# Scores and key transposes in one matmul per head, weighted keys on VectorE

### What is the reference?

```python
b = jnp.cumsum(fc, axis=-1)
D = b[..., :, None] - b[..., None, :] + ic[..., None, :]
D = jnp.where(causal, D, NEG)
inter = b + m[..., None]
mt = jnp.maximum(inter, jnp.max(D, axis=-1))
S = jnp.einsum('bhtd,bhsd->bhts', qc, kc) * jnp.exp(D - mt[..., None])
w_inter = jnp.exp(inter - mt)
num = jnp.einsum('bhts,bhsd->bhtd', S, vc) + w_inter[..., None] * jnp.einsum('bhvk,bhtk->bhtv', C, qc)
den = jnp.sum(S, axis=-1) + w_inter * jnp.einsum('bhk,bhtk->bht', n, qc)
h = num / jnp.maximum(jnp.abs(den), jnp.exp(-mt))[..., None]
ws = jnp.exp(b[..., -1:] - b + ic - mL[..., None])
C_new = decay[..., None, None] * C + jnp.einsum('bhs,bhsv,bhsk->bhvk', ws, vc, kc)
n_new = decay[..., None] * n + jnp.einsum('bhs,bhsk->bhk', ws, kc)
```

### What was edited?

One matmul per head, with the keys stationary, now has 256 moving columns: an identity matrix, copied in front of `z`, and the queries. It yields the transposed keys and the scores side by side in banks 4 and 7. The transposes of keys on TensorE go, and so do ScalarE's four scaled copies; VectorE multiplies the keys by their weights in two operations after it has weighted the scores. The transposes of values move to bank 6 and ahead of the second fill, the scores' matmul takes one wait more (bank 7 read out), and `M_FILL` is cut in another way.

```diff
-M_FILL = ((2, 1, 1, 1), (2, 2, 1, 1), (2, 2, 1, 1), (2, 2, 1, 1), (2, 1, 0, 0))
+M_FILL = ((1, 1, 3), (2, 1, 3), (2, 1, 3), (2, 1, 3), (2, 1, 0))
...
-        z = place("z", [P, 4 * MH, T])
+        z_all = place("z", [P, P + 4 * MH * T])
+        z = z_all[:, P:].rearrange("p (n t) -> p n t", n=4 * MH)
...
+            pool.wait_ge(s_const, 16)
+            nc.gpsimd.tensor_copy(z_all[:, 0:P], ident).then_inc(s_idc, 1)
...
-                    A(vtok[0:r, :, 0:MD], psum[0:r, 7, :].rearrange("p (h d) -> p h d", h=MH), ACT.Copy).then_inc(s_vev, 1)
-
-                def weighted_keys(p):
-
-                    r = rows(p)
-                    act.wait_ge(s_tk, NP * l + p + 1)
-                    act.wait_ge(s_gtd, l + 1)
-                    for h in range(MH):
-                        ins = A(ktok[0:r, h], psum[0:r, 7, h * MD:(h + 1) * MD], ACT.Copy, scale=gT[0:r, p, 0, h:h + 1])
-                    ins.then_inc(s_kev, 1)
+                    A(vtok[0:r, :, 0:MD], psum[0:r, 6, :].rearrange("p (h d) -> p h d", h=MH), ACT.Copy).then_inc(s_vev, 1)
...
                     fill("m", p, 0)
-                    head_squares(p)
                     if p < NP - 1:
                         values(p + 1)
+                    head_squares(p)
                     fill("m", p, 1)
                     if p < NP - 1:
                         scores_exp(p + 1)
                     head_factor(p)
-                    if p < NP - 1:
-                        weighted_keys(p + 1)
                     fill("m", p, 2)
-                    fill("m", p, 3)
...
-                    V.tensor_tensor(sw[0:r, :, 0:r], ch(4, p)[0:r], eexp[0:r, :, 0:r], ALU.mult).then_inc(s_sw, 1)
+                    pairs = lambda buf: buf[0:r].rearrange("p (k h) t -> p k h t", k=2)[:, :, :, 0:r]
+                    scores = psum[0:r, 4:8:3, :].rearrange("p k (h b t) -> p k h b t", h=2, b=2)[:, :, :, 1, 0:r]
+                    V.tensor_tensor(pairs(sw), scores, pairs(eexp), ALU.mult).then_inc(s_sw, 1)
+                    if l or p:
+                        dve.wait_ge(s_u, NP * l + p)
+                    else:
+                        dve.wait_ge(s_kvo, 16 * 6)
+                    if p == 0:
+                        dve.wait_ge(s_gtd, l + 1)
+                    for k in range(2):
+                        keys = psum[0:r, (4, 7)[k], :].rearrange("p (h b d) -> p h b d", h=2, b=2)[:, :, 0, :]
+                        ins = V.tensor_tensor(ktok[0:r, 2 * k:2 * k + 2], keys, gT[0:r, p, 0, 2 * k:2 * k + 2].rearrange(
+                            "p (h o) -> p h o", o=1).to_broadcast([r, 2, MD]), ALU.mult)
+                    ins.then_inc(s_kev, 1)
...
                     if p:
                         pe.wait_ge(s_st, NP * l + p)
+                        pe.wait_ge(s_hx, MH * (NP * l + p))
                     for h in range(MH):
-                        ins = M(psum[0:r, 4, head(p, h)], z[:, h, cs], z[:, 4 + h, cs], start=True, stop=True)
+                        at = P + (4 + h) * T + p * P
+                        ident_and_query = z_all[:, 0:2 * at].rearrange("p (b c) -> p b c", b=2)[:, :, 0:P]
+                        out = psum[0:r, (4, 7)[h // 2], h % 2 * 256:(h % 2 + 1) * 256].rearrange("p (b c) -> p b c", b=2)
+                        ins = M(out, z[:, h, cs], ident_and_query, start=True, stop=True)
                     ins.then_inc(s_swp, 1)
...
-                def token_major(p, tile, signal):
+                def values(p):
                     r = rows(p)
                     for h in range(MH):
-                        ins = TR(psum[0:r, 7, h * MD:(h + 1) * MD], z[:, tile + h, pair_cols(p)], ident)
-                    ins.then_inc(signal, 1)
+                        ins = TR(psum[0:r, 6, h * MD:(h + 1) * MD], z[:, 8 + h, pair_cols(p)], ident)
+                    ins.then_inc(s_tv, 1)
...
                 scores(0)
                 exponents(0)
-                token_major(0, 0, s_tk)
                 fill(l, "a", NC, 0)
                 fill(l, "p", 0, 0)
-                pe.wait_ge(s_kev, NP * l + 1)
+                pe.wait_ge(s_ao, NC * (l + 1))
                 pe.wait_ge(s_evac, TILES * l + S_WOA)
-                token_major(0, 8, s_tv)
+                values(0)
                 fill(l, "p", 0, 1)
-                pe.wait_ge(s_ao, NC * (l + 1))
...
                     if p:
                         from_state(p)
+                    if p < NP - 1:
+                        if p:
+                            pe.wait_ge(s_ownc, (NP - 1) * l + p)
+                        else:
+                            pe.wait_ge(s_hx, MH * (a + 1))
+                        values(p + 1)
                     fill(l, "m", p, 1)
                     if p < NP - 1:
                         scores(p + 1)
-                        pe.wait_ge(s_hx, MH * (a + 1))
-                        token_major(p + 1, 8, s_tv)
                         exponents(p + 1)
                     fill(l, "m", p, 2)
-                    if p < NP - 1:
-                        pe.wait_ge(s_vev, a + 2)
-                        token_major(p + 1, 0, s_tk)
-                    fill(l, "m", p, 3)
```

More of the change, by code:

```diff
@@ L269, in hymba_step @@
         s_aoh, s_ao = sem("s_aoh"), sem("s_ao")
-        s_tv, s_vev, s_tk, s_kev = sem("s_tv"), sem("s_vev"), sem("s_tk"), sem("s_kev")
+        s_tv, s_vev, s_kev = sem("s_tv"), sem("s_vev"), sem("s_kev")
         s_e, s_ex, s_swp, s_sw = sem("s_e"), sem("s_ex"), sem("s_swp"), sem("s_sw")
@@ L277, in hymba_step @@
         s_zclear = sem("s_zclear")
+        s_idc = sem("s_idc")
         s_ncr, s_bd = sem("s_ncr"), sem("s_bd")
@@ L751, in _ @@
                 scores_exp(0)
-                weighted_keys(0)
                 fill("a", NC, 0)
@@ L1439, in _ @@
                 fill("m", NP - 1, 2)
-                fill("m", NP - 1, 3)
                 fill("m", NP, 0, late=False)
@@ L1977, in _ @@
                 pe.wait_ge(s_rcon, 1)
+                pe.wait_ge(s_idc, 1)
                 scores(0)
                 exponents(0)
-                token_major(0, 0, s_tk)
                 fill(l, "a", NC, 0)
                 fill(l, "p", 0, 0)
-                pe.wait_ge(s_kev, NP * l + 1)
+                pe.wait_ge(s_ao, NC * (l + 1))
                 pe.wait_ge(s_evac, TILES * l + S_WOA)
-                token_major(0, 8, s_tv)
+                values(0)
                 fill(l, "p", 0, 1)
-                pe.wait_ge(s_ao, NC * (l + 1))
                 for p in range(NP):
```

### What did one profiled run look like?

One profiled execution on the slowest core, in us unless ns is written; L12 is line 12 of the kernel. 1 busy time (PEld: TensorE's weight loads), 2 busy tenths in 40 slices (PEclk: granted clock), 3 DMA queues, 4 the chain that ended last, 5 costly groups with the idle time before them and its releaser, 6 DMA issues.

```text
span 1315.7 us, 24594 instructions
## 1 busy us (share of the span) xinstructions
PE 1296.2 (99%) x9943; PEld 1264.8 (96%) x9943; DVE 897.3 (68%) x1504; ACT 611.2 (46%) x1134; POOL 62.6 (5%) x43
## 2 busy tenths in 40 slices
PE   7999999999999999999999999999999999999998
PEld 6999899999999999999999998999999999999997
DVE  7776787798586475586666768878965846846734
ACT  6324335488256155165242333456852732822833
POOL 0000001000000000000610000000000000000032
PEclk9999999999999999999999999999999999999999
DMA  7322220223232232222252222212322322322312
GB/s 220 82 71 66 64 65 33 81 72 121 65 97 97 66 94 96 90 69 96 84 123 71 65 65 65 65 33 81 97 97 65 97 97 65 114 77 74 119 65 73
DMA packets 115630, 109.74 MB, mean 83 GB/s; under 512 B 18830, under 2 KB 109398, under 8 KB 115542
## 3 DMA queue, kind: packets, MB, share of 16 engines
q1 hardware_dynamic: 110256, 104.54, 26.3%
q10 hardware_dynamic: 5286, 3.97, 1.0%
HBM read 104.69 MB, written 3.81 MB: 82 GB/s over the span
## 4 chain that ended last, share of the span: by engine, by line
PE 89%; DVE 6%; ACT 3%; issue 1%; DMA 0%; SPq 0%; ACTq 0%; DVEq 0%
PE psum L1717 56%; PE psum L2039 8%; PE psum L2041 8%; PE psum L2040 8%; PE psum L1770 1%; PE psum L1859 1%; PE psum L1955 1%; PE psum L1947 1%; PE psum L1920 1%; PE psum L1936 1%; PE psum L1964 1%; ACT w_hi L545 1%; PE psum L1892 1%; PE psum L1888 1%; PE psum L1877 0%
## 5 line engine op out<-in xcount | busy, mean ns | idle before, releaser
L1717 PE MATMUL psum<-hid_h,w_hi 128*128 128x288 f32 x1232 | 266.6, 297 | 0.0
L1717 PE MATMUL psum<-hid_l,w_hi 128*128 128x288 f32 x1232 | 263.8, 295 | 0.0
L1717 PE MATMUL psum<-hid_h,w_lo 128*128 128x288 f32 x1232 | 263.7, 295 | 0.0
L1717 PEld LDWEIGHTS psum<-hid_h,w_hi 128*128 128x128 f32 x1232 | 197.3, 188 | 1.1 <-issue 0.3
L1717 PEld LDWEIGHTS psum<-hid_h,w_lo 128*128 128x128 f32 x1232 | 197.6, 188 | 0.0
L1717 PEld LDWEIGHTS psum<-hid_l,w_hi 128*128 128x128 f32 x1232 | 197.4, 188 | 0.0
L1717 PE MATMUL psum<-xh,w_hi 128*128 128x288 f32 x800 | 178.9, 305 | 2.8 <-ACT x L590 1.9
L1602 DVE TENSOR_TENSOR tmp<-psum,rms 128x576 f32<-128x576 f32 x63 | 47.7, 758 | 185.9 <-PE psum L1717 185.8
L1717 PE MATMUL psum<-xh,w_lo 128*128 128x288 f32 x800 | 172.1, 296 | 0.0
L1717 PE MATMUL psum<-xl,w_hi 128*128 128x288 f32 x800 | 172.0, 296 | 0.0
L803 ACT ACTIVATE w_hi<-stage 128x1024 fp32r<-128x1024 f32 x64 | 67.7, 1058 | 219.0 <-PE psum L1717 218.2
(11 more groups left out here) (331 smaller groups left out, 2546.8 us busy)
## 6 DMA issues: line engine op xcount, KB each, us to landing
stage<-in_w_up SPq DMA_DIRECT2D x32, 1024.0 KB, 5.6
stage<-in_w_down SPq DMA_DIRECT2D x32, 1024.0 KB, 5.1
stage<-in_w_in SPq DMA_DIRECT2D x18, 1024.0 KB, 5.2
stage<-in_w_in SPq DMA_DIRECT2D x16, 256.0 KB, 4.4
stage<-in_w_out SPq DMA_DIRECT2D x8, 512.0 KB, 6.9
stage<-in_w_out SPq DMA_DIRECT2D x4, 1024.0 KB, 5.7
z<-in_x_prompt SPq DMA_DIRECT2D x4, 512.0 KB, 5.6
out<-z SPq DMA_DIRECT2D x3, 512.0 KB, 2.7
```

The lines of the kernel that those rows point to most:

```text
L1717: ins = M(acc[t % 2][:, a, :], lhs(w), mov[:, k, a * HALF:(a + 1) * HALF], start=first and n == 0, stop=last and n == 2)
```

### What were the times without the change?

| What | Before |
| --- | --- |
| Time, median of 3 runs | 1317.18 us |
| Profiled execution: its own time / its span | 1317.47 us / 1315.7 us |
| TensorE matmul busy | 1296.2 us (99%) |
| TensorE weight loads busy | 1264.8 us (96%) |
| VectorE busy | 897.3 us (68%) |
| ScalarE busy | 611.2 us (46%) |
| Granted TensorE clock | 0.999 of full speed |

### What did the forecast say?

TensorE, busy for 99% of the span, was taken as the bound. Terms 5.2 + 2.2 + 1.9 - 1.3 = 8.0 us, less a little for overlapping waits, gave 1324.5 us, 80% between 1319.5 and 1328.0.

### What happened to the run time?

Change in run time: +0.79%.

The kernel after takes 1327.46 us (median of 4 runs, 1327.08 to 1328.09) against 1317.20 us before: a ratio of 1.0079 (95% interval 1.0063 to 1.0095), 10.3 us slower.

The account below looks back on a forecast made before the run.

Parts of the forecast that it names:

- Wider matmul: Scores and key transposes on TensorE: eight 256-column float32 instructions cost 0.47 us more per pair, about 5.2 us in all.
- Wait for bank 6 in pair 0: Before pair 0's values: one unit would end near 202.8, but VectorE frees bank 6 at 203.89; 1.1 us per layer.
- Waits for bank 7 ahead of the scores: Pairs 1 to 3: scores need bank 7 free at 235.49, TensorE arrives at 235.17; 0.3 us, six times.
- About 1.3 us of waits for weighted scores and keys may go: TensorE's existing waits for weighted scores and keys may go, a gain of about 1.3 us against the losses.
- VectorE and ScalarE have idle time there: Where the change acts, moving key copies between these engines pays only if TensorE waited for them, which it hardly did.
- waits that might overlap: A little taken off the 8.0 us sum of the terms because some waits overlap.

### Why the direction was right and the size too small

Forecast were 1324.5 us (1319.5 to 1328.0), measured 1327.46 us. The kernel lost 10.3 us where the forecast had 7.3.

**The main cause.** TensorE was busy for 99% of the span before, so the time follows what stands in its own stream. The wide float32 matmul, identity and queries in one, keeps TensorE longer than the score matmul and the transpose that it replaced: with separate matmuls put back and all else as changed, the kernel took 1323.2 us instead of 1327.5, so 4.3 of the 10.3 us are the wide matmul alone. The other 6.0 us are waits of TensorE: for PSUM banks that the new order needs earlier, and for VectorE, where the key copies stand ahead of work that TensorE needs. They are a larger sum but of several waits; the wide matmul is the largest single part that a run separated.

**Wider matmul, forecast 5.2 us: right mechanism, right size or up to a fifth too large.** It was priced from a float32 matmul of 288 columns. In the trace after, eight wide matmuls of a full pair cost 0.41 us more than what they replaced, start to start, where 0.47 was forecast, and those of a sample pair 0.88 us: 5.0 us in all, between the 4.3 us by the medians and the forecast. The forecast took the price of the removed key transposes, 0.35 us, from the row of the values' transposes; the keys' took the same in the kernel before (207.03 to 207.38). Leaving the identity's columns out brought 8.6 us; made by separate transposes the same keys cost 4.3 us. The Trainium skill, page "FP8 and Floating Point Precision", section "TensorE Precision Notes", says that true float32 takes four passes through the array. The trace agrees in kind: each float32 matmul is two instructions, and one with 256 columns goes at about 0.21 us, where one of the units with 288 columns goes at 0.135 us.

**Wait for bank 6 in pair 0, forecast 1.1 us per layer: right.** The values' transposes could have started at 203.67 us and started at 204.74, when VectorE had read the bank: 1.07 us.

**Waits for bank 7 ahead of the scores, forecast 0.3 us six times: right.** One of them, from 217.45 to 217.76 us, is 0.31 us.

**"About 1.3 us of waits for weighted scores and keys may go": about 0.9 us went.** In each layer it was some 0.2 us ahead of the sample pair's own products (0.29 us between starts before, 0.09 us after) and some 0.2 us in pair 1, where own products and state products took 2.01 us before (208.26 to 210.27) and 1.78 us after (210.60 to 212.38). In the sample pair itself these and the transposes back took 2.56 us before (239.43 to 241.99) and 2.52 us after (244.25 to 246.77): the wait for the keys that the profile named there gave back next to nothing.

**"VectorE and ScalarE have idle time there": the step that failed.** VectorE is busy for 68% of the span, and the forecast took from this that two more operations in each pair cost nothing. What counts is their place in VectorE's order: the copies stand ahead of work that TensorE waits for. At the head of each layer they stand ahead of the evacuation of a projection tile (VectorE reads it out of its bank), and TensorE's first transposes of values waited for it (0.69 us between starts: 198.36 possible, 199.05 taken; twice, 1.4 us, forecast at nothing). The evacuation ended at 198.91; without the 0.66 us of copies it would have ended at about 198.25 (an estimate from these rows), before TensorE came. In another order of units the copies cost more, 3.1 us (below). The wait for the gating, VectorE's multiplication of the head outputs by the output gate, also rose, from 0.8 to 1.3 us, but this is not shown to be the copies': with them back on ScalarE and the units shifted it was 1.3 us too.

Last, the forecast's terms made 8.0 us, and 0.7 was taken off for waits that might overlap; the runs show no such relief. Together, by starts in the trace: 5.0 (wide matmul) + 2.1 (bank 6) + 1.9 (bank 7) + 1.4 (the evacuation) + 0.4 (the gating) - 0.9 (weighted scores and keys) = about 9.9 of the 10.3 us.

**Why the unit counts could not save it.** The counts of the change put three units behind the exponents, which gives VectorE's copies time, and pay with the waits for banks ahead of the scores. With one unit moved ahead of the scores, most of those waits vanished and the time stayed (1328.3 us): TensorE then waited 3.6 instead of 1.3 us for the gating. With narrow matmuls in that order (and one unit more ahead of the first values) the kernel took 1322.0 us; with the copies also cut to 4 of 128 columns in eight of ten pairs 1319.7 us; with them given back to ScalarE 1318.9 us. So both halves of the change lose: the one matmul per head on TensorE, and the copy on VectorE through what it delays. Open is the last 1.7 us between 1318.9 and 1317.2 us: it belongs to what was left of the new order, and no run separates it.

### What carries over to other kernels?

Sharing a stationary operand between two products saves weight loads (9943 before, 9903 after), and here that did not pay for the longer matmuls: price the wider matmul by the nearest row of the same type, and ask whether a transpose through the array is being swapped for a true float32 product. Before work is moved to an engine with idle time, look at what that engine does next and who waits for it: here 0.75 us for each pair, on an engine busy for 68%, cost about 3 us in the kernel with separate matmuls and shifted units. When shifting a wait only makes another one grow, the chain behind both, not their place, is what to shorten.

### What did the runs show of the hardware that was not expected?

VectorE's subtraction for the low parts of the weights takes 1.22 us alone, and much longer when it starts while GpSimd's multiplication runs (GpSimd's spans in a profile are rough). In the kernel after, in pair 1 of layer 0 (GpSimd's line and VectorE's, from its timeline):

```profile
211.74 1.28 POOL L505 TENSOR_TENSOR bd<-ncr,rconst 128x512 fp32r<-128x512 f32 x1 [8.24 <-PE psum L1953]
212.05 2.05 DVE L1029 TENSOR_TENSOR w_lo<-stage,w_hi 128x1024 fp32r<-128x1024 f32 x1
```

GpSimd ended at 213.02 us; from there to VectorE's end at 214.10 it is 1.08 us, not much less than the subtraction needs by itself. So VectorE seems to have got little done in the 0.97 us before. Three more cases fit: in the kernel before, pair 1, the overlap was 0.49 us and the subtraction took 1.57 us, 0.35 over; with the copies back on ScalarE, pair 1, 0.80 and 1.87 us, 0.65 over; with the copies on VectorE, the narrow matmuls and the shifted units, pair 3, 0.66 us (GpSimd from 231.76 to 232.70) and 1.75 us, 0.53 over. Where VectorE is first, GpSimd's operation is the longer one, as in pair 3 of the kernel after, with 1.50 us instead of those 0.94:

```profile
234.05 1.22 DVE L1029 TENSOR_TENSOR w_lo<-stage,w_hi 128x1024 fp32r<-128x1024 f32 x1
234.36 1.50 POOL L505 TENSOR_TENSOR bd<-ncr,rconst 128x256 fp32r<-128x256 f32 x1 [9.59 <-PE psum L1953]
```

So a delay of VectorE by the copies is made larger when it pushes the next operation behind the start of GpSimd's: in pair 3 with separate matmuls and shifted units the subtraction took 1.75 us with the copies on VectorE, and with them on ScalarE, where it began 0.39 us before GpSimd (231.90 and 232.29), 1.22 us.

The Trainium skill, page "SBUF — State Buffer", section "Who interferes with whom", says that a VectorE instruction with two SBUF inputs contends with a GpSimd instruction that reads SBUF, and that the order of issue decides which of the two blocks. The trace agrees: both operations are of that kind, the one that started later was the lengthened one, and VectorE's excess was 0.83 us (2.05 - 1.22) beside 0.97 us of overlap.
